# Output stage of the first block: transposes two tiles behind, a shared root, three row buffers, the first recurrent products between

## The diff under test

The transposes of tile t-2, no longer of t-1, stand behind the products of tile t, and the last two groups of transposes stand between the first products of recurrent block 0, which are issued half by half (columns 0 to 511 of lin and gate first, which need the rows of the first four tiles alone). VectorE takes the RMS root of tile t-1 together with the layer-norm root of tile t in one run over two columns. ScalarE, not VectorE, takes the transposed rows with the gain, in eight activations per tile. The rows have three buffers instead of two. Recurrent blocks 0 and 1 are written out in front of the loop, which begins at its second turn; the work of each is as before.

```diff
-        xr = [at(f"xr{n}", [P, D], C0 + 4096 * n) for n in range(2)]
+        xr = [at(f"xr{n}", [P, D], C0 + (0, 4096, 28672)[n]) for n in range(3)]
...
@@ SyncE
                 if t < NT:
-                    if t >= 2:
-                        sp.wait_ge(S(f"rows_stored{t % 2}"), 16 * (t // 2))
-                        sp.wait_ge(S("rows_normed"), t - 1)
-                    sp.dma_start(xr[t % 2], I["x"][0, t * P:(t + 1) * P, :]).then_inc(S(f"rows_full{t % 2}"), 16)
+                    if t == 2:
+                        sp.wait_ge(S("rows_full0"), 16)
+                    elif t >= 3:
+                        sp.wait_ge(S(f"rows_stored{(t - 3) % 2}"), 16 * ((t - 3) // 2 + 1))
+                        sp.wait_ge(S("rows_normed"), t - 2)
+                    sp.dma_start(xr[t % 3], I["x"][0, t * P:(t + 1) * P, :]).then_inc(S(f"rows_full{t % 2}"), 16)
...
@@ TensorE
-            for t in range(NT + 1):
-                if t < NT:
-                    if t >= 2:
-                        pe.wait_ge(S("xr_added"), t - 1)
-                    for c in range(2):
-                        last = products(pair[t % 2][:, c * HALF:(c + 1) * HALF],
-                                        [(regB[:, k, t * P:(t + 1) * P], ring[:, c, k]) for k in range(KT)])
-                    last.then_inc(S("o_rows_ready"), 1)
-                if t >= 1:
-                    pe.wait_ge(S("rows_normed"), t)
-                    if t >= 3:
-                        pe.wait_ge(S("rows_taken"), t - 2)
-                    for k in range(KT):
-                        last = nc.tensor.transpose(pair[2 + (t - 1) % 2][:, k * P:(k + 1) * P],
-                                                   hx[(t - 1) % 2][:, k * P:(k + 1) * P], ident)
-                    last.then_inc(S("rows_turned"), 1)
+            def turn_rows(t):
+                pe.wait_ge(S("rows_normed"), t + 1)
+                if t >= 2:
+                    pe.wait_ge(S("rows_taken"), t - 1)
+                for k in range(KT):
+                    last = nc.tensor.transpose(pair[2 + t % 2][:, k * P:(k + 1) * P], hx[t % 2][:, k * P:(k + 1) * P], ident)
+                last.then_inc(S("rows_turned"), 1)
+
+            for t in range(NT):
+                if t >= 2:
+                    pe.wait_ge(S("xr_added"), t - 1)
+                for c in range(2):
+                    last = products(pair[t % 2][:, c * HALF:(c + 1) * HALF],
+                                    [(regB[:, k, t * P:(t + 1) * P], ring[:, c, k]) for k in range(KT)])
+                last.then_inc(S("o_rows_ready"), 1)
+                if t >= 2:
+                    turn_rows(t - 2)
...
+            def lru_product(par, m, c):
+                w = ring[:, 2 + par].rearrange("p k n -> p (k n)")
+                return products(pair[m][:, c * HALF:(c + 1) * HALF],
+                                [(w[:, m * 1024 + k * P:m * 1024 + (k + 1) * P],
+                                  regA[:, k, c * HALF:(c + 1) * HALF]) for k in range(KT)])
...
+            pe.wait_ge(slot_full[2], LOADED * (used[2] + 1))
+            pe.wait_ge(S("lru_w_full0"), 32)
+            pe.wait_ge(S("rows_taken"), NT // 2)
+            pe.wait_ge(S("xr_added"), NT - 1)
+            lru_product(0, 0, 0)
+            turn_rows(NT - 2)
+            pe.wait_ge(S("xr_added"), NT)
+            lru_product(0, 1, 0)
+            turn_rows(NT - 1)
+            pe.wait_ge(S("rows_taken"), NT)
+            lru_product(0, 0, 1).then_inc(S("lin_ready"), 1)
+            lru_product(0, 1, 1).then_inc(S("gate_ready"), 1)
+            lru_gates(0, 0)
+            lru_block(1, 1, LOADED * (used[3] + 1), 32)
+            with pe.Fori(1, KT // 2) as i:
...
@@ ScalarE
-            for t in range(NT):
-                act.wait_ge(S("rows_ready"), t + 1)
-                if t >= 1:
-                    act.wait_ge(S("rows_rms"), t)
-                nc.scalar.activation(sqj, xr[t % 2], ACT.Square, accum_out=sm["ss"][:, 0:1]).then_inc(S("rows_squared"), 1)
-                act.drain()
+            for t in range(NT + 2):
+                if t >= 2:
+                    act.wait_ge(S("rows_turned"), t - 1)
+                    for k in range(KT):
+                        last = nc.scalar.activation(regA[:, k, (t - 2) * P:(t - 1) * P],
+                                                    pair[2 + t % 2][:, k * P:(k + 1) * P], ACT.Copy,
+                                                    scale=cols[:, ROW["norm_mix"] + k:ROW["norm_mix"] + k + 1])
+                    last.then_inc(S("rows_taken"), 1)
+                if t < NT:
+                    act.wait_ge(S("rows_ready"), t + 1)
+                    if t >= 1:
+                        act.wait_ge(S("rows_rms"), t)
+                    nc.scalar.activation(sqj, xr[t % 3], ACT.Square, accum_out=sm["ss"][:, 0:1]
+                                         ).then_inc(S("rows_squared"), 1)
+                    act.drain()
...
@@ VectorE
-                    rsqrt(sm["r1"][:, 0:1], sm["v1"][:, 0:1], 1)
+                if t >= 1:
+                    v.wait_ge(S("rows_squared"), t)
+                    ts(sm["v1"][:, 1:2], sm["ss"][:, 0:1], 1.0 / D, EPS, ALU.mult, ALU.add).then_inc(S("rows_rms"), 1)
+                own = slice(0 if t < NT else 1, 2 if t else 1)
+                rsqrt(sm["r1"][:, own], sm["v1"][:, own], own.stop - own.start)
+                if t < NT:
                     after(ts, x, x, gm_mv[:, 0, 0:1], sm["r1"][:, 0:1], ALU.subtract, ALU.mult).then_inc(S("xr_normed"), 1)
                 if t >= 1:
-                    turned_with_gain(t - 1, 0, "norm_mix", regA)
-                if t < NT:
-                    v.wait_ge(S("rows_squared"), t + 1)
-                    after(ts, sm["v1"][:, 0:1], sm["ss"][:, 0:1], 1.0 / D, EPS, ALU.mult, ALU.add).then_inc(S("rows_rms"), 1)
-                    rsqrt(sm["r2"][:, 0:1], sm["v1"][:, 0:1], 1)
-                    if t >= 2:
-                        v.wait_ge(S("rows_turned"), t - 1)
-                    after(ts, hx[t % 2], xr[t % 2], sm["r2"][:, 0:1], None, ALU.mult).then_inc(S("rows_normed"), 1)
+                    if t >= 3:
+                        v.wait_ge(S("rows_turned"), t - 2)
+                    after(ts, hx[(t - 1) % 2], xr[(t - 1) % 3], sm["r1"][:, 1:2], None, ALU.mult
+                          ).then_inc(S("rows_normed"), 1)
```

More of the change, by code:

```diff
@@ L427, in _ @@
                 if t < NT:
-                    if t >= 2:
-                        sp.wait_ge(S(f"rows_stored{t % 2}"), 16 * (t // 2))
-                        sp.wait_ge(S("rows_normed"), t - 1)
-                    sp.dma_start(xr[t % 2], I["x"][0, t * P:(t + 1) * P, :]).then_inc(S(f"rows_full{t % 2}"), 16)
+                    if t == 2:
[4 more added lines that the diff above has]
+                    sp.dma_start(xr[t % 3], I["x"][0, t * P:(t + 1) * P, :]).then_inc(S(f"rows_full{t % 2}"), 16)
                 if t >= 1:
                     sp.wait_ge(S("rows_ready"), t)
-                    sp.dma_start(x1_dram[(t - 1) * P:t * P, :], xr[(t - 1) % 2]).then_inc(S(f"rows_stored{(t - 1) % 2}"), 16)
+                    sp.dma_start(x1_dram[(t - 1) * P:t * P, :], xr[(t - 1) % 3]).then_inc(S(f"rows_stored{(t - 1) % 2}"), 16)
             w2 = I["w_in_2"][0]
@@ L662, in _ @@
                 pool.wait_ge(S("xr_normed"), t + 1)
-                nc.gpsimd.tensor_tensor(xr[t % 2], xr[t % 2], ln_g, ALU.mult)
+                nc.gpsimd.tensor_tensor(xr[t % 3], xr[t % 3], ln_g, ALU.mult)
                 pool.drain()
-                nc.gpsimd.tensor_tensor(xr[t % 2], xr[t % 2], ln_b, ALU.add).then_inc(S("rows_ready"), 1)
+                nc.gpsimd.tensor_tensor(xr[t % 3], xr[t % 3], ln_b, ALU.add).then_inc(S("rows_ready"), 1)
             pool.wait_ge(once("heads_done"), nth("heads_done", 1))
@@ L963, in _ @@
+            for t in range(NT):
[7 more added lines that the diff above has]
+                    turn_rows(t - 2)
             slot_done(pe, 0)
             slot_done(pe, 1)
-            with pe.Fori(0, KT // 2) as i:
-                for par in range(2):
[L969 to L992, removed]
@@ new lines, in lru_product, with lru_gates @@
+            def lru_product(par, m, c):
[3 more added lines that the diff above has]
+                                  regA[:, k, c * HALF:(c + 1) * HALF]) for k in range(KT)])
+            def lru_gates(b, par):
+                w = ring[:, 2 + par].rearrange("p k n -> p (k n)")
+                pe.wait_ge(S("xc_ready"), b + 2)
+                for m in range(2):
+                    pe.wait_ge(S(("r_taken", "i_taken")[m]), b + 1)
+                    for c in range(2):
+                        last = nc.tensor.matmul(pair[2 + m][:, c * HALF:(c + 1) * HALF],
+                                                w[:, 2048 + m * P:2048 + (m + 1) * P],
+                                                xc[par][:, c * HALF:(c + 1) * HALF], start=True, stop=True)
+                    last.then_inc(S(("r_ready", "i_ready")[m]), 1)
+                pe.drain()
```

(16 more changed lines are left out.)

## The program it belongs to

```python
# first block, at its end
x = layer_norm(DN_ALPHA * x + y @ w_out[layer], ln_g[layer], ln_b[layer])
...
# second block, at its start
h = rms_norm(x, norm_mix[layer])
proj = h @ w_in[layer]
lru_in, lru_gate, q, k, v, g_lru, g_attn = jnp.split(proj, splits, axis=-1)
xc = causal_depthwise_conv(lru_in, conv_w[layer], conv_b[layer])
hr = rg_lru(xc, lru_wa[layer], lru_ba[layer], lru_wx[layer], lru_bx[layer], lru_lambda[layer])
```

## The kernel as it stood

| what | value |
|---|---|
| time, median of 3 runs | 3162.82 us (3162.78 to 3170.12) |
| profiled execution, own time | 3160.5 us |
| its span in the profile | 3158.7 us |
| TensorE (PE) matmul busy | 2881.8 us, 91% of the span |
| VectorE (DVE) busy | 1101.7 us, 35% |
| ScalarE (ACT) busy | 587.0 us, 19% |
| GpSimd (POOL) busy | 218.7 us, 7% |
| chain that ended last | PE 68%, DVE 13%, issue 9%, ACT 3% |
| mean granted TensorE clock | 0.952 |

### Its profile

How to read it: one execution, slowest core, us unless ns; L and a number is a source line. 1 busy time by engine, 2 the same in 40 slices (tenths; PEclk the granted TensorE clock), 3 DMA queues, 4 the chain that set the end, 5 groups by cost and what they waited for, 6 DMA issues and landing times.

```text
span 3158.7 us, 25317 instructions
## 1 busy us (share of the span) xinstructions
PE 2881.8 (91%) x8587; PEld 1441.3 (46%) x8587; DVE 1101.7 (35%) x2156; ACT 587.0 (19%) x1219; POOL 218.7 (7%) x205
## 2 busy tenths in 40 slices
PE   8999988889999999998998899998864999999994
PEld 5333444334444455555554444444452444444442
DVE  4876434524320013555555312323440111111113
ACT  1111021024320013443343300013300000000000
POOL 3333001200000000000000000000002000000002
PEclk9899998999999999999999999998967999999997
DMA  5001101121210010000000052120252899998997
GB/s 161 34 0 41 66 1 54 60 56 40 84 53 20 0 44 20 21 21 21 20 27 27 1 206 80 67 80 1 102 220 83 320 335 338 328 346 328 333 333 284
DMA packets 183635, 367.72 MB, mean 116 GB/s; under 512 B 10517, under 2 KB 58001, under 8 KB 183537
## 3 DMA queue, kind: packets, MB, share of 16 engines
q1 hardware_dynamic: 168000, 315.54, 28.4%
q0 software_dynamic: 10928, 34.21, 3.2%
q10 hardware_dynamic: 4608, 16.78, 1.3%
HBM read 320.86 MB, written 45.65 MB: 116 GB/s over the span
## 4 chain that ended last, share of the span: by engine, by line
PE 68%; DVE 13%; issue 9%; ACT 3%; DVEq 2%; POOL 2%; DMA 1%; POOLq 1%; SPq 0%; ACTq 0%
PE psum L179 61%; DVE ho_mx L1749 2%; ACT e L1588 2%; DVEq L1748 2%; DVE wmix L1749 1%; PE psum L860 1%; DVE wmix L2184 1%; PE psum L987 1%; PE psum L1347 1%; PE psum L814 1%; POOLq L664 1%; POOL xr L665 1%; DVE qkv L1749 1%; DVE qkv L2155 1%; DVE hs_ss L2151 1%
## 5 line engine op out<-in xcount | busy, mean ns | idle before, releaser
L179 PE MATMUL psum<-regA,ring 128*128 128x512 f32 x1536 | 681.8, 603 | 9.8 <-issue 5.7
L179 PEld LDWEIGHTS psum<-regA,ring 128*128 128x128 f32 x1536 | 294.6, 194 | 384.5 <-issue 382.4
L179 PE MATMUL psum<-ring,regA 128*128 128x384 f32 (+1 forms) x1280 | 461.9, 518 | 2.8 <-DVE regC L1749 1.4
L179 PE MATMUL psum<-slots,xgT 128*128 128x512 f32 x1024 | 448.2, 596 | 1.4 <-DVE xgT L2384 1.4
L179 PEld LDWEIGHTS psum<-ring,regA 128*128 128x128 f32 x1280 | 244.4, 195 | 196.4 <-issue 73.6
L179 PEld LDWEIGHTS psum<-slots,xgT 128*128 128x128 f32 x1024 | 193.3, 191 | 233.5 <-issue 231.7
L179 PE MATMUL psum<-slots,aT 128*128 128x512 f32 x512 | 225.1, 592 | 0.9 <-DVE aT L2398 0.9
L179 PE MATMUL psum<-regB,ring 128*128 128x512 f32 x512 | 221.5, 592 | 0.6 <-issue 0.6
L2384 DVE TENSOR_TENSOR xgT<-psum,cols 128x1024 f32<-128x1024 f32 x32 | 39.2, 1225 | 470.7 <-PE psum L1347 417.2
L179 PEld LDWEIGHTS psum<-regB,ring 128*128 128x128 f32 x512 | 97.1, 190 | 123.7 <-issue 123.7
L179 PEld LDWEIGHTS psum<-slots,aT 128*128 128x128 f32 x512 | 94.9, 190 | 108.7 <-issue 108.7
(11 more groups left out here) (479 smaller groups left out, 2656.4 us busy)
## 6 DMA issues: line engine op xcount, KB each, us to landing
slots<-in_w_gate_up_dram SPq DMA_DIRECT2D x64, 2048.0 KB, 14.6
slots<-in_w_down_dram SPq DMA_DIRECT2D x32, 2048.0 KB, 9.8
ring<-in_w_in_dram SPq DMA_DIRECT2D x40, 512.0 KB, 5.9
ring<-in_w_in_dram SPq DMA_DIRECT2D x8, 2048.0 KB
y_scratch<-ys ACTq DMA_DIRECT2D x32, 512.0 KB, 8.6
x_scratch<-xr SPq DMA_DIRECT2D x24, 512.0 KB, 2.6
ring<-in_w_out_dram SPq DMA_DIRECT2D x4, 2048.0 KB
xr<-x_scratch SPq DMA_DIRECT2D x16, 512.0 KB, 4.0
```

The lines of the kernel that those rows point to most:

```text
L179: last = nc.tensor.matmul(o, l, r, start=(n == 0), stop=(n == len(terms) - 1))
```

## Measured

Run time stayed within half a per cent, down by 0.4%.

| what | before | after |
|---|---|---|
| time, median | 3169.16 us (3160.91 to 3171.75, 7 runs) | 3153.63 us (3151.01 to 3156.26, 7 runs) |
| ratio to before | | 0.996, 95% interval 0.9949 to 0.997 |
| profiled execution, own time; span | 3160.5; 3158.7 us | 3155.88; 3154.1 us |
| PE matmul busy | 2881.8 us, 91% | 2875.3 us, 91% |
| DVE busy | 1101.7 us, 35% | 1096.2 us, 35% |

A forecast was written before the change was run, and what follows sets the result against it. TensorE was taken as held tile by tile by a serial chain on other engines, then by late weights. Block 0 would end at 662 instead of 672.9, a gain of 11 to 12 us: 3151 us, range 3145 to 3158.

The forecast's parts named there:

- Total: Whole kernel: 3151 us, a gain of 11 to 12 us; faster 0.66, within 0.3% 0.28, slower 0.06.
- TensorE runs through the tiles: Stage before recurrent block 0: TensorE runs without idle from 520.05 to about 608; last residual add 16 us earlier.
- The chain left per tile: Work on VectorE, GpSimd and ScalarE left per tile: estimated 10 to 11 us, under TensorE's 14.82 us.
- Behind the last tile the weights hold the first recurrent products: Ahead of block 0: weights, issued behind the last store, come 15.4 us earlier; products start about 628.3, not 643.76.
- The first recurrent block: Block 0: 29.18 us plus two transpose groups (2 us) and a copy wait (2.5 us), ending at 662 instead of 672.9.
- The wait for ScalarE's copies: Inside recurrent block 0: a wait for ScalarE's eight copies of the last tile, estimated at 2.5 us.
- The way to slower: Block 0: TensorE's clock stays at its lower level throughout, its 27 us double, time about 3177 us; slower 0.06.
- Given back later: Behind block 0: TensorE, busy there, keeps the gain of 11 to 12 us.

## Review

### Why the prediction was right, and where it was not

The main cause of the gain is that TensorE no longer waits for the rows' chain tile by tile. Before, VectorE, GpSimd, ScalarE and again VectorE had to bring a tile to its normed rows before TensorE could transpose it, and TensorE could not start the next products ahead of that. With the transposes two tiles behind, from the first residual add to the last it is 100.5 us instead of 117.7, 17.2 us less; 6.0 of these are lost again between the last add and the gates of recurrent block 0, which leaves the 11.2 us. That this comes from the place of the transposes and not from less work on VectorE was tested: with both roots and the taking of the transposed rows put back on VectorE, and the transposes left two tiles behind, it is still 100.5 us, and so it is with the first recurrent block left whole. What the third row buffer contributes was not tried by itself. By estimate it is little: with two buffers the load of a tile's rows could go out only when hx of two tiles before is written, at 597.44 us for the add at 601.74, and these loads landed 4.1 us after their issue by the median of the trace of after, so they would come about when they are needed.

- **Total.** 3151 us was predicted, a gain of 11 to 12 us; measured were 3153.63 us and a gain of 0.4%, 12.7 us (9.5 to 16.2). In the stage itself, up to the gates of recurrent block 0, the gain is 11.2 us; the forecast's own terms add up to 10.9 (672.9 less 662), which it rounded up. That the total comes so near is in part luck, as the forecast started from 3162.82 us, the median of three runs, and seven runs of the kernel before gave 3169.16.
- **TensorE runs through the tiles: right.** From the second tile's add to the last one's 88 us were forecast and 86.8 us measured. The chain left per tile, the shared root, the normalisation, GpSimd's two passes and the square, was estimated at 10 to 11 us; for a steady tile it takes 10.4 us (590.39 to 600.82) of the tile's 14.61, and VectorE waits 4.65 us for the last tile's products.
- **Behind the last tile the weights hold the first recurrent products: right.** They are queued behind the last store. 20.3 us from the last add to these products were forecast and 19.95 measured, with 19.11 us of idle that the load of a recurrent weight ends. With the weights queued early that idle was 0.48 us, and the kernel took 3133.47 us, 0.9894 of the time before. That took 18.1 us more out of the stage, against the 11.2 of the change itself. That the start fits so well is in part luck: the forecast carried over the 4.87 us of before between the issue of the last weight and these products, though there they waited for VectorE's copies of the last rows, not for weights. With the change, where the weights do end the wait, it is 4.38 us.
- **The first recurrent block: right in kind, a term too small.** 33.7 us were forecast and 34.8 measured. The term that was mis-sized is the clock: the forecast carried over the block's time of before, 29.18 us, with a low start that cost about 1.5 us there, and here the first 16 products took 10.09 us where the next 16 took 7.03, 3.1 us more. Before, the last tile's transposes had run at the low clock ahead of the block; now the block's own products come first. The wait for ScalarE's copies, estimated at 2.5 us, was 2.27.
- **What the forecast did not ask: whether dividing that block helps at all.** It took the split as given. With the block left whole behind the last transposes the stage was 3.7 us shorter, 151.6 us. The first half of the products, which needs only the rows of the first four tiles, waits for the same late weights, and the second half then waits again for the last tile's copies. With the weights queued early the divided block's stage took 137.2 us, while the whole block had waited for the last rows and not for weights, so by estimate the division pays then.
- **The way to slower did not come.** It was a TensorE clock that stays at the lower level through the whole block, and some 3177 us. The clock was at 0.50 at the start of the block and at 1.00 from 11 us on, not low throughout.
- **Given back later: nothing that shows.** From the gates of block 0 to the end it is 2485.9 us before and 2483.0 after, and with the weights early 2483.8.

### What to carry to other kernels

When a serial chain on other engines releases the bound engine tile by tile, issue its consumer as many tiles behind as the chain is long. Where the work that each tile still waits for then takes less than the bound engine's own tile, as 10.4 us against 14.61 here, shortening it shows no gain in the tiles: with VectorE's work put back they took the same 100.5 us. Before the wait behind the last tile is filled with work of the next stage, follow what that work itself waits for: here its weights stood in the same queue behind the last store, and moving the loads took 18.1 us out of the stage, more than the reordering's 11.2. Work divided in order to fill an idle costs its own breaks between the parts, here 3.7 us in all, as long as its operands come late.

### What the runs showed of the hardware

One instruction became nearly four times as long where it was moved to. VectorE's write of hx took 0.75 us before, where GpSimd was idle, and takes 2.88 us after, where it begins together with GpSimd's multiplication by ln_g. Two timelines of VectorE, one tile of before, then a steady and the last tile of after:

```profile
607.25 0.75 DVE L1749 TENSOR_SCALAR hx<-xr,sm_r 128x1024 f32<-128x1024 f32 x1
```

```profile
594.56 2.88 DVE L1779 TENSOR_SCALAR hx<-xr,sm_r 128x1024 f32<-128x1024 f32 x1
...
632.47 0.75 DVE L1779 TENSOR_SCALAR hx<-xr,sm_r 128x1024 f32<-128x1024 f32 x1
```

GpSimd after, both passes of the same steady tile and the second pass of the last:

```profile
594.54 2.34 POOL L665 TENSOR_TENSOR xr<-xr,ln_g 128x1024 f32<-128x1024 f32 x1 [9.87 <-DVE xr L1779]
597.03 2.61 POOL L667 TENSOR_TENSOR xr<-xr,ln_b 128x1024 f32<-128x1024 f32 x1
...
625.89 2.60 POOL L667 TENSOR_TENSOR xr<-xr,ln_b 128x1024 f32<-128x1024 f32 x1
```

hx ends at 597.44, 0.56 us behind GpSimd's pass, as if most of it had been held until the pass was over, and GpSimd's next pass is 0.27 us longer than the 2.34 us it had before. Behind the last tile, with GpSimd idle, hx takes 0.75 us again, and so it does in the kernel with VectorE's work put back, where hx comes later than both passes. The Trainium skill, "SBUF — State Buffer", section "Who interferes with whom", says that VectorE and GpSimd share a pair of ports, that an instruction in one of VectorE's two-port modes contends for it, and that the one that comes second is blocked fully; this trace agrees in kind, with the 2.88 us beside 0.75 and hx issued 0.02 us behind GpSimd's pass; no row shows the mode in which hx ran. Within the tiles it cost nothing, since VectorE had 4.65 us to spare. Behind the last tile it cost some: GpSimd's second pass takes 2.60 us there, the last store follows it, and the weights that end the idle follow the store, so by estimate they come 0.26 us later for it.

In the kernel with VectorE's work put back, an operation of 128x1 elements in the second root, which takes 0.16 us elsewhere, begins within GpSimd's second pass and lasts to its end (599.32 and 599.31 us); what holds it was not tested:

```profile
597.50 1.82 DVE L1770 SCALAR_TENSOR_TENSOR rs_a<-rs_b,rs_a 128x1 f32<-128x1 f32 x1
```
